# Ends of stages in a three-block network: running sums of squares in PSUM, VectorE's shares a tile later, banks taken by when they were let go

## What was changed

`sum_squares` keeps the running sum in a PSUM bank for all ends but the first of the kernel; only its last addition writes `acc0`. `last_sums` is new: VectorE adds tile `m` to `h` first and does its share of tile `m - 1` (low half and running sum) after it. `bank` for the running sum is taken ahead of the stage's last blocks, and nearly all blocks of the feed-forwards and the end of the mixer take their banks by `ANY`; the last blocks of `ffn(0)` have a list of seven. `steps.now` is set in more places, so that the notes of when a bank is let go are in VectorE's order.

```diff
--- before.py
+++ after.py
@@ -670,6 +670,8 @@
                         w.wait_ge(*at("grs", g))
                         spread(("qw", g), small("gq", g), ANY)
                 for m in range(NT):
+                    if m == 0:
+                        bank(("acc", "s1"), ANY)
                     linear([("o", 3, m)], [[wt("ssm_w_out", 0, 12 + j, m) for j in range(4)]], [12, 13, 14, 15],
                            lambda j: ("x", "g", 12 + j), ANY)
 
@@ -682,21 +684,21 @@
                 if n == 2:
                     final_norm()
                 if n == 3:
-                    sum_of("s6", ALL)
+                    sum_of("s6", ANY)
                     w.wait_ge(*at("rstd", "s6"))
-                    spread(("s6", "w"), small("s6"), ALL)
+                    spread(("s6", "w"), small("s6"), ANY)
                 linear([("gate", n, 0), ("up", n, 0), ("gate", n, 1), ("up", n, 1)], [gate(0), up(0), gate(1), up(1)], X8,
-                       x_at, ALL)
+                       x_at, ANY)
                 if n == 2:
                     w.wait_ge(*at("rstd", "s4"))
-                    spread(("s4", "w"), small("s4"), ALL)
+                    spread(("s4", "w"), small("s4"), ANY)
                 if n < 2:
                     s = ("s1", "s3")[n]
-                    sum_of(s, ALL)
+                    sum_of(s, ANY)
                     w.wait_ge(*at("rstd", s))
-                    spread((s, "w"), small(s), ALL)
-
-                def back(g, of=ALL):
+                    spread((s, "w"), small(s), ANY)
+
+                def back(g, of=ANY):
                     js = GROUPS[g]
                     for m in range(NT):
                         linear([("down", n, g, m)], [[down(j, m) for j in js]], [8 + 4 * (g % 2) + i for i in range(len(js))],
@@ -705,21 +707,25 @@
                 for g, js in enumerate(GROUPS):
                     for j in js:
                         if j >= 2:
-                            linear([("gate", n, j)], [gate(j)], X8, x_at, ALL)
-                            linear([("up", n, j)], [up(j)], X8, x_at, ALL)
+                            linear([("gate", n, j)], [gate(j)], X8, x_at, ANY)
+                            linear([("up", n, j)], [up(j)], X8, x_at, ANY)
                     if g:
                         back(g - 1)
+                if n == 0:
+                    bank(("acc", "s2"), (7,))
+                    back(len(GROUPS) - 1, (2, 0, 5, 1, 6, 3, 4))
+                    return
                 if n == 1:
-                    bank(("acc", "s4"), (0,))
-                    bank(("acc2", "s4"), (1,))
-                    back(len(GROUPS) - 1, (2, 3, 4, 5, 6, 7))
-                else:
-                    back(len(GROUPS) - 1)
+                    bank(("acc", "s4"), ANY)
+                    bank(("acc2", "s4"), ANY)
+                if n == 2:
+                    bank(("acc", "s5"), ANY)
+                back(len(GROUPS) - 1)
 
             def final_norm():
-                sum_of("s4", ALL, True)
+                sum_of("s4", ANY, True)
                 w.wait_ge(*at("rstd", "s4b"))
-                spread(("s4", "w2"), small("s4b"), ALL)
+                spread(("s4", "w2"), small("s4b"), ANY)
 
             def conformer():
                 def x_at(i):
@@ -799,7 +805,12 @@
                 def pw2(m):
                     return column("cv_w_pw2", 0, m)
 
-                linear([("p2", m) for m in range(4)], [pw2(m) for m in range(4)], list(range(8, 16)), y_at, CB)
+                def acc_bank(i):
+
+                    if i == NT - 1:
+                        bank(("acc", "s3"), XB)
+
+                linear([("p2", m) for m in range(4)], [pw2(m) for m in range(4)], list(range(8, 16)), y_at, CB, acc_bank)
                 for m in range(4, NT):
                     linear([("p2", m)], [pw2(m)], list(range(8, 16)), y_at, CB)
 
@@ -899,9 +910,10 @@
                         spread(("ow", n), small("ob", n), ANY)
                 for m in range(NT):
                     linear([("bb", m)], [[wt("w_branch_b_2", 0, k, m) for k in range(4)]], [12, 13, 14, 15],
-                           lambda k: ("x", "ob", k), ALL)
+                           lambda k: ("x", "ob", k), ANY)
+                bank(("acc", "s6"), ANY)
                 for m in range(NT):
-                    linear([("wo", m)], [column("w_out_2", 0, m)], X8, lambda i: ("x", "m", i), ALL)
+                    linear([("wo", m)], [column("w_out_2", 0, m)], X8, lambda i: ("x", "m", i), ANY)
 
             mamba()
             ffn(0)
@@ -938,9 +950,7 @@
                         w.wait_ge(*at(*BEFORE[s]))
                     A(XH[:, m, :], h[:, m, :], ACT.Copy, scale=V(gain, j + m)).then_inc(*did(("xhi", s, m)))
                 if m == 0:
-                    if s != "s0":
-                        w.wait_ge(*at(*ACC_BEFORE[s]))
-                    A(ps("acc", s) if s == "s4" else acc0, h[:, m, :], ACT.Square).then_inc(*did(("sq", s, m)))
+                    A(ps("acc", s) if s != "s0" else acc0, h[:, m, :], ACT.Square).then_inc(*did(("sq", s, m)))
                 else:
                     if m > 2:
                         w.wait_ge(*at("acc", s, m - 2))
@@ -1451,17 +1461,30 @@
                     w.wait_ge(*at("sq", s, m))
                     if m > 1:
                         w.wait_ge(*at("acc", s, m - 1))
-                    if s != "s4":
+                    if s == "s0":
                         TT(acc0, acc0, tmp[2 + m % 2], ADD).then_inc(*did(("acc", s, m)))
                     else:
-                        a, b = ps("acc", s), ps("acc2", s)
+                        if last:
+                            w.wait_ge(*at(*ACC_BEFORE[s]))
+                        a = ps("acc", s)
                         TT(acc0 if last else a, a, tmp[2 + m % 2], ADD).then_inc(
                             *did(("acc", s, m), *((("free", "acc", s),) if last else ())))
+                    if s == "s4":
+                        b = ps("acc2", s)
                         w.wait_ge(*at("sq2", s, m))
                         if m > 1:
                             w.wait_ge(*at("acc2", s, m - 1))
                         TT(rs[1] if last else b, b, tmp[m % 2], ADD).then_inc(
                             *did(("acc2", s, m), *((("free", "acc2", s),) if last else ())))
+
+            def last_sums(v, s, step, key, **how):
+
+                for m in range(NT + 1):
+                    steps.now = steps.now[0], step + m
+                    if m < NT:
+                        add_h(v, m, key(m), **{k: how[k](m) for k in how})
+                    if m and s:
+                        sum_squares(s, m - 1)
 
             def invert(key, v):
                 w.wait_ge(*at("sd", *key))
@@ -1697,9 +1720,7 @@
                                 low(8 + 4 * par + j - 1, zs[j - 1], ("g", 4 * g + j - 1))
                     if what in ("E", "o", "D"):
                         gates()
-                for m in range(NT):
-                    add_h(4, m, ("o", 3, m))
-                    sum_squares("s1", m)
+                last_sums(4, "s1", 1000, lambda m: ("o", 3, m))
 
             def spread_rows(n, of, gain, v):
 
@@ -1752,6 +1773,7 @@
 
                 def pair(g, i, j):
                     t, y, u = ff_t[j % 4], ps("gate", n, j), ps("up", n, j)
+                    steps.now = steps.now[0], 20 * g + i + 1
                     w.wait_ge(*at("sum", "gate", n, j))
                     if n < 2:
                         TT(y, y, r, MUL).then_inc(*did(("fy", n, j)))
@@ -1780,10 +1802,8 @@
                 scale = None if n < 2 else gains[(None, None, 0, 2)[n]][1]
 
                 def back(g, s=None):
-                    for m in range(NT):
-                        add_h(v0 + g, m, ("down", n, g, m), None if scale is None else cols(scale, m))
-                        if s:
-                            sum_squares(s, m)
+                    last_sums(v0 + g, s, 20 * g + 25, lambda m: ("down", n, g, m),
+                              scale=lambda m: None if scale is None else cols(scale, m))
 
                 for g, js in enumerate(GROUPS):
                     late = []
@@ -2014,9 +2034,7 @@
                     if i + 2 < NT:
                         less_mean(i + 2)
                     low(8 + i, cv[i], ("cv", i))
-                for m in range(NT):
-                    add_h(11, m, ("p2", m), bias=V("b_pw2", m))
-                    sum_squares("s3", m)
+                last_sums(11, "s3", 1000, lambda m: ("p2", m), bias=lambda m: V("b_pw2", m))
 
             def mixer():
                 invert(("s5",), small("s5")[:, 0:4])
@@ -2129,6 +2147,7 @@
                         STT(tmp[2], tmp[2], gs, ps("ow", n), MUL, MUL).then_inc(*did(("on", n), ("free", "ow", n)))
                         low(12 + n, tmp[2], ("ob", n))
                 for m in range(NT + 1):
+                    steps.now = 5, 900 + m
                     if m < NT:
                         w.wait_ge(*at("sum", "bb", m))
```

(4 more changed lines are left out.)

## The computation

```
h = x
h = h + mamba2_mixer(rmsnorm(h))            # stage 0
h = h + swiglu_ffn(rmsnorm(h))              # stage 1, ffn(0)
h = h + conformer_conv_module(rmsnorm(h))   # stage 2
h = h + swiglu_ffn(rmsnorm(h))              # stage 3, ffn(1)
x = rmsnorm(h)
x = x + 0.5 * g1 * swiglu(modulate(rmsnorm(x), sh1, sc1))     # stage 4, ffn(2)
x = x + g2 * (merged(window_attention, diff_attention) @ w_out)   # stage 5, mixer
x = x + 0.5 * g3 * swiglu(modulate(rmsnorm(x), sh3, sc3))     # stage 6, ffn(3)

rmsnorm(x, g) = x * rsqrt(mean(x*x over features) + eps) * g
swiglu = (silu(u @ w_gate) * (u @ w_up)) @ w_down             # 22 tiles of 128 hidden features
```

## The kernel as it stood

| what | before |
|---|---|
| median of 3 runs | 2526.17 us (2525.43 to 2526.27) |
| the profiled execution | 2526.34 us, its span 2524.5 us |
| TensorE (PE) busy | 2454.5 us, 97% |
| VectorE (DVE) busy | 1252.6 us, 50% |
| ScalarE (ACT) busy | 921.2 us, 36% |
| GpSimd (POOL) busy | 1041.9 us, 41% |
| mean granted clock of TensorE | 0.986 |

### Profiler output for the unedited kernel

The page is one execution under the profiler, slowest core; times in us unless marked ns, Lnnn a source line. Parts: engine busy times, 40 slices in busy tenths (PEclk is TensorE's granted clock), DMA queues, the critical chain, the costliest instruction groups (busy, mean ns, idle before and its releaser), DMA issues.

```text
span 2524.5 us, 31376 instructions
## 1 busy us (share of the span) xinstructions
PE 2454.5 (97%) x12915; PEld 1990.7 (79%) x12915; DVE 1252.6 (50%) x2020; ACT 921.2 (36%) x1531; POOL 1041.9 (41%) x480
## 2 busy tenths in 40 slices
PE   8999997999999999999999999999999999999999
PEld 6778886888887887788888788887776678788887
DVE  7776667454444797554434632224466545422222
ACT  3434443222223486222223232223567642122221
POOL 4344434544443311744444544443322234544443
PEclk9999998999999999999999999999999999999999
DMA  4112222454442210454432223322211122232322
GB/s 157 50 62 81 71 81 79 160 179 160 154 145 87 88 35 26 150 183 160 165 101 94 88 97 100 96 97 92 68 59 59 51 76 92 84 100 92 100 95 89
DMA packets 70990, 252.69 MB, mean 100 GB/s; under 512 B 8000, under 2 KB 8512, under 8 KB 70848
## 3 DMA queue, kind: packets, MB, share of 16 engines
q1 hardware_dynamic: 58752, 210.27, 25.6%
q10 hardware_dynamic: 12096, 40.42, 4.4%
HBM read 248.56 MB, written 2.10 MB: 99 GB/s over the span
## 4 chain that ended last, share of the span: by engine, by line
PE 87%; DVE 9%; ACT 2%; issue 1%; POOL 0%; ACTq 0%; DMA 0%; DVEq 0%; POOLq 0%
PE ps L510 26%; PE ps L512 26%; PE ps L511 26%; DVE tmpm L1432 1%; DVE arena L1432 1%; PE ps L559 1%; PE ps L552 1%; PE ps L742 1%; PE ps L744 1%; PE ps L743 1%; DVE XL L1441 1%; DVE XL L1432 1%; PE ps L528 1%; PE ps L891 1%; DVE summ L1455 1%
## 5 line engine op out<-in xcount | busy, mean ns | idle before, releaser
L2164 POOL TENSOR_TENSOR WL<-raw,WH 128x1024 fp32r<-128x1024 f32 x391 | 948.7, 2429 | 1225.2 <-ACT WH L930 1218.4
L510 PE MATMUL ps<-XH,WH 128*128 128x512 f32 x3160 | 1251.6, 396 | 39.7 <-DVE XL L1432 15.6
L511 PE MATMUL ps<-XL,WH 128*128 128x512 f32 x3160 | 1240.2, 392 | 0.0
L512 PE MATMUL ps<-XH,WL 128*128 128x512 f32 x3160 | 1239.6, 392 | 0.0
L510 PEld LDWEIGHTS ps<-XH,WH 128*128 128x128 f32 x3160 | 599.4, 190 | 175.9 <-issue 17.7
L511 PEld LDWEIGHTS ps<-XL,WH 128*128 128x128 f32 x3160 | 599.6, 190 | 124.8 <-issue 2.1
L512 PEld LDWEIGHTS ps<-XH,WL 128*128 128x128 f32 x3160 | 598.7, 189 | 125.9
L930 ACT ACTIVATE WH<-raw 128x1024 fp32r<-128x1024 f32 x306 | 322.4, 1057 | 733.8 <-PE ps L512 607.7
L1432 DVE SCALAR_TENSOR_TENSOR arena<-arena,ps 128x512 f32<-128x512 f32 x88 | 60.4, 687 | 516.5 <-ACT arena L1129 505.7
L2162 POOL CAST WH<-raw 128x1024 fp32r<-128x1024 f32 x85 | 93.8, 1104 | 235.8 <-PE ps L512 212.8
L1432 DVE SCALAR_TENSOR_TENSOR h<-ps,der,h 128x512 f32<-128x512 f32 x104 | 77.4, 750 | 160.2 <-PE ps L512 160.1
(11 more groups left out here) (260 smaller groups left out, 1795.0 us busy)
## 6 DMA issues: line engine op xcount, KB each, us to landing
raw<-in_w SPq DMA_DIRECT2D x394, 512.0 KB, 3.3
arena<-in_w_mod ACTq DMA_DIRECT2D x72, 512.0 KB, 3.7
o_out<-h SPq DMA_DIRECT2D x8, 256.0 KB, 2.0
h<-in_x SPq DMA_DIRECT2D x4, 256.0 KB, 7.7
h<-in_x ACTq DMA_DIRECT2D x4, 256.0 KB, 6.6
raw<-in_w SPq DMA_DIRECT2D x2, 256.0 KB, 4.2
arena<-in_c ACTq DMA_DIRECT2D x1, 512.0 KB, 4.3
vec<-in_vec ACTq DMA_DIRECT2D x1, 295.5 KB, 9.8
```

Source lines behind the costliest of these rows:

```text
L510: e.matmul(b, wh, XH[:, x, :], start=i == 0, stop=False)
L511: e.matmul(b, wh, XL[:, x, :], start=False, stop=False)
L512: p = e.matmul(b, wl, XH[:, x, :], start=False, stop=i == len(slots) - 1)
L2164: e.tensor_tensor(lo, x, hi.bitcast(F32), SUB).then_inc(*did(("split", c)))
```

## Timing with the edit

The edit saved 0.89% of the run time.

| | before | after |
|---|---|---|
| median | 2526.22 us (2525.43 to 2526.55, 4 runs) | 2502.87 us (2502.22 to 2504.16, 4 runs) |
| ratio, 95% interval | | 0.9911 [0.9899, 0.9923] |
| span of the profiled execution | 2524.5 us | 2501.2 us |
| TensorE busy | 2454.5 us | 2447.3 us |
| VectorE busy | 1252.6 us | 1237.9 us |

What follows compares the result with a forecast made beforehand. TensorE, busy 97% of the span, was taken to bound the kernel. Waits of 14.6 us plus slow matmuls made 20 us gained; less 2 us given back, -18 us: 2508 us predicted, range 2503 to 2518.

Steps and rivals of the forecast that it cites:

- these waits and the slow matmuls: Ends of Mamba stage and first feed-forward: TensorE's waits of 10.8 and 3.8 us and slow matmuls go, 20 us in all.
- slow matmuls at each end: After each of the two waits, TensorE's matmuls take 0.77 and 0.43 us before returning to 0.23; about 2.7 us each end.
- all three causes: At the Mamba end: running sum, VectorE's idle and late bank all go; VectorE's 2 us per tile matches TensorE's 2.8.
- the idle of 0.79 us a tile: At the Mamba end VectorE idles 0.79 us per tile while ScalarE rounds; the next residual sum would fill it.
- the late bank: TensorE's next bank in the fixed turn is the last tile's; the next stage would open in banks long free.
- The term for the running sum: VectorE's running sum, all operands in SBUF, takes up to 2.88 us; in PSUM about 0.7 expected.
- The term given back at the three ends with a normalisation: Second and third feed-forward, mixer: tile 6's running sum follows the last residual sum, 0.5 to 1 us each, 2 together.
- The rival, slower by 7 us: VectorE keeps its pace, TensorE has only seven banks, up to 2.9 us added at three ends: 2533 us; slower, chance 0.03.

## Looking back

### Why the prediction was nearly right, and where the missing 5 us came from

**The main cause.** TensorE bounds this kernel, and at the ends of the Mamba stage and of the first feed-forward it stood still for VectorE: VectorE needed up to 5.4 us at the first and 3.7 at the second for a tile of the residual stream (add, wait for ScalarE's rounding, low half, running sum) against TensorE's 2.7 us for its twelve matmuls, because low halves and, at the Mamba end, running sums were drawn out; and the next stage opened in a bank that only the last of these tiles let go. That cost waits of 10.8 and 3.8 us, and after each a stretch of matmuls at 0.43 instead of 0.23 us. After the change TensorE is busy without a break from 411 to 445 us at a granted clock of 1.00, where it had idled 10.8 us with a clock of 0.84 and then 0.61. Measured between matching matmuls of the two traces, the Mamba end gave 13.6 us and the first feed-forward's end 6.9, which is 20.5 of 23.3 us.

**The claim that these waits and the slow matmuls would go: right.** 20 us were forecast for both, 20.5 were measured. Each wait cost more than itself, as forecast: the 10.8 us of the Mamba end brought 13.6, the 3.8 of the first feed-forward 6.9. (The forecast's 2.7 us of slow matmuls at each end, "12 or so times 0.2, and 0.5 for the first", add up to 2.9; 2.8 and 3.0 came back.)

**The claim that the change "takes all three causes away" (the running sum of 2.88 us, the idle of 0.79 us a tile, the late bank), as if all three counted: only partly right.** The three parts are not a sum. With the banks taken by time of release and nothing else, the kernel gained 15 us (2510.9): TensorE went on, but VectorE was then some 15 us behind and TensorE met the delay 22 us later, as a wait of 4.6 us for the root of the sum of squares. The new order alone gave 8.6 us (2517.6), since VectorE was still 5 us late at the Mamba end. VectorE's two parts, with the running sum's bank away from where TensorE opens, gave 21 us in the old turn of banks (2505.0). With free banks, either of VectorE's parts was enough: 2504.3 with the sum in PSUM and the old order, 2500.5 with the sum in SBUF and the new order. Nor was the idle of 0.79 us by itself what made VectorE late: in the kernel before, the tiles at the Mamba end whose low half and sum were not drawn out came 2.7 us apart with that idle in them, TensorE's own pace. What is needed is that VectorE comes close to TensorE's pace, and that the one tile of delay left is not waited for; there are several ways to it.

**The term for the running sum: right in size, without effect on the time beside the new order.** It was said to fall from 2.88 to about 0.7 us, and it took 0.69 at most in all 36 sums. Yet with the sum left in SBUF, drawn out to 2.88 us as before, the kernel took 2500.5 us, not more than the change's 2502.9. Only with the old order did it count: with free banks, 2510.9 us with the sum in SBUF and 2504.3 with it in PSUM. The difference of 2.4 us in favour of SBUF is no merit of the sum that a wait would show. Of the 3.0 us between the two traced executions, 1.5 and 0.8 lie behind two waits that both have, of 4.2 us in the conformer and 2.5 us at the opening of the third feed-forward: over the five us behind them the granted clock was 0.50 and 0.52 in the change, 0.71 and 0.70 with the sum in SBUF.

**The term given back at the three ends with a normalisation (second and third feed-forward, mixer): right in kind, a little smaller.** 2 us were forecast. TensorE now waits 1.5 us at each for the running sum of tile 6, which comes behind the last residual sum; before, it waited 1.0, 1.1 and 1.1 us there for ScalarE's squares or the last residual sum. Between matching matmuls the three ends lost 0.3, 0.1 and 0.8 us: 1.2 together.

**What the sum left out.** First, the conformer's end, on which the prediction put nothing: the kernel before waited 1.7 us there for GpSimd's split of weights, the wait is gone, and 2.0 us were gained. It is gone in every kernel with the new order, there in full in the one with the other two parts and the old order, and 0.5 us long with the banks alone, so it goes with the order; how the order removes it was not followed up. Second, the mixer: two waits of TensorE there, 0.8 and 0.7 us, are gone in the trace after, and 1.7 us were gained. All seven kernels but the new order alone have the new notes of when a bank is let go; these six gained 1.4 to 2.0 us from the third feed-forward to the mixer's last blocks, and the new order alone lost 0.1 and kept both waits. So it comes with the notes, which by the program also choose the banks of the mixer; the prediction took the choice of banks to act at the openings alone. Third, 1.8 us were gained before the first of the changed ends. In the other six kernels the same stretch gave 0.1 to 2.2 us and followed none of the three parts, so no part of the change can be credited with it. Against these stand 1.5 us lost in the conformer, behind the wait of 4.2 us that both traces have. With half a microsecond more from the two big ends and 0.8 less given back, this makes up the 5 us between forecast and measurement; none of these terms stood in the sum.

**The rival, slower by 7 us because VectorE keeps its pace and TensorE has only seven banks.** It fell, but a part of it is real: with the fixed turn of banks and both of VectorE's parts, TensorE was led into the running sum's bank and waited 2.6 and 2.4 us for it, and the kernel took 2518.7 us; with that bank laid out of the way it took 2505.0. The banks by time of release protect the change from its own PSUM sum.

**What stays open.** Why the clock stayed low longer behind the same wait in one trace than in another was not settled, nor whether the kernel with its sum in SBUF is faster by these 2.4 us in every execution for that reason: one execution of each was traced.

### What to carry to other kernels

At a hand-over between an engine that sets the time and one that follows it, look for both things: whether the follower keeps the pace for each tile (here 0.79 us idle for a third engine and a sum of 2.88 us), and which buffer the leader opens next (here the follower's last one). Mending the buffer alone moved the delay here to the next thing that the leader needed from the follower, 22 us on, so follow the chain on past the wait that is gone; a buffer newly held for long must not lie where a fixed turn comes next. And count parts of a change one by one: of three here, any two (2500.5 to 2505.0 us, the sum's bank out of the way) did about what all three did (2502.9), and the row that shrank most (2.88 to 0.69 us) added nothing to the other two.

### What the runs showed of the hardware

The slow matmuls did not follow every wait of TensorE. In the stretches behind waits of 10.8 us (the kernel before), 5.3 us (the new order alone) and 2.6 us (both of VectorE's parts in the fixed turn, the running sum's bank in the way) the granted clock was 0.61, 0.50 and 0.56, where 0.5 is 1.2 and 1.0 is 2.4 GHz. Behind waits of 1.0 and 1.8 us (the same kernel with that bank out of the way) it was 1.00, but behind another wait of 1.8 us (the new order alone) 0.81, so the wait's length by itself did not decide. Nor did it behind a wait of 4.2 us in the conformer that these kernels share: over the five us that follow, the clock was 0.69 in the kernel before, 0.50 after the change and 0.71 with the sum in SBUF. With its two short waits at a clock of 1.00, the kernel with the bank out of the way took 2505.0 us, where 2507 or more had been expected.
